# Expert weights in chunks of 2 MB with runs of 16 KB, in a ring of 8 instead of 16

### Which function is being tuned?

```python
def moe_ffn(h, router_w, router_b, w_in, b_in, w_out, b_out):
    logits = (h @ router_w + router_b).astype(jnp.float32)
    top_val, top_idx = lax.top_k(logits, TOP_K)          # 4 of 32
    gates = jax.nn.softmax(top_val, axis=-1)
    ...
    def expert_block(args):
        xblk, e = args
        hc = xblk @ w_in[e] + b_in[e]                    # 1024 -> 2048
        glu, lin = hc[:, :D_FF], hc[:, D_FF:]
        glu = jnp.minimum(glu, SWIGLU_LIMIT)
        lin = jnp.clip(lin, -SWIGLU_LIMIT, SWIGLU_LIMIT)
        act = glu * jax.nn.sigmoid(SWIGLU_ALPHA * glu) * (lin + 1.0)
        return act @ w_out[e] + b_out[e]                 # 1024 -> 1024
    ...
```

### What was edited?

A chunk is now 2 MB: 256 rows of one expert's up-projection, or 512 rows of one expert's down-projection, with neighbouring rows (two or four) in one partition, so that each partition reads 16 KB in one run. The ring has 8 slots, the same memory. Since the rows of a step are now every second (or fourth) row, `pack` and `turn` take columns with that stride, and a copy of the gains in the same order is made at the start. The preloads at the start are regrouped.

```diff
-CHUNK_F = 2048
-RING = 16
-JOB_CHUNKS = 2 * KD + KD
+ROWS_IN, ROWS_OUT = 2, 4
+CHUNK_F = ROWS_IN * 2 * F
+RING = 8
+IN_CHUNKS = 2 * KD // ROWS_IN
+JOB_CHUNKS = IN_CHUNKS + 2 * KD // ROWS_OUT
...
-EXTRA = 4
+EXTRA = 2
...
-                if r < 2 * KD:
+                if r < IN_CHUNKS:
                     k, e = divmod(r, 2)
-                    src = moe_w_in[0, bass.ds(quad * EPI + 2 * job + e, 1), k * P:(k + 1) * P, :]
-                    dst = buf.rearrange("p (a f) -> p a f", a=1)
-                    src = src.rearrange("a p f -> p a f")
+                    rows = slice(k * ROWS_IN * P, (k + 1) * ROWS_IN * P)
+                    src = moe_w_in[0, bass.ds(quad * EPI + 2 * job + e, 1), rows, :]
+                    src = src.rearrange("a (p b) f -> p a (b f)", b=ROWS_IN)
                 else:
-                    k = r - 2 * KD
-                    src = moe_w_out[0, bass.ds(quad * EPI + 2 * job, 2), k * P:(k + 1) * P, :]
-                    src = src.rearrange("a p d -> p a d")
-                    dst = buf.rearrange("p (a d) -> p a d", a=2)
-                sp.dma_start(dst, src).then_inc(full, 16)
+                    k, e = divmod(r - IN_CHUNKS, 2)
+                    rows = slice(k * ROWS_OUT * P, (k + 1) * ROWS_OUT * P)
+                    src = moe_w_out[0, bass.ds(quad * EPI + 2 * job + e, 1), rows, :]
+                    src = src.rearrange("a (p b) d -> p a (b d)", b=ROWS_OUT)
+                sp.dma_start(buf.rearrange("p (a f) -> p a f", a=1), src).then_inc(full, 16)
...
-            sp.wait_ge(bias_split, 1)
-            fill_ring(5, 0, 5)
             for b in range(2):
                 sp.wait_ge(w_low_ready, UNITS * (GV + b + 1))
                 load_w_out(b)
             sp.wait_ge(units_used, UNITS * 6)
-            for slot in range(5):
+            sp.wait_ge(bias_split, 1)
+            for slot in range(3):
                 fill_ring(slot, 0, slot)
             sp.wait_ge(gla_summed, 2)
             sp.wait_ge(att_psum, 2)
-            for slot in range(6, 12):
+            for slot in range(3, 6):
                 fill_ring(slot, 0, slot)
+            sp.wait_ge(att_mixed, 1)
+            fill_ring(7, 0, 7 + RING)
+            sp.wait_ge(mix_psum, 4)
             fill_extra(0)
+            fill_ring(6, 0, 6 + RING)
             sp.wait_ge(glaT_psum, 2)
-            fill_extra(2)
-            sp.wait_ge(att_mixed, 1)
-            for slot in range(14, RING):
-                fill_ring(slot, 0, slot + RING)
-            sp.wait_ge(mix_psum, 4)
+            sp.wait_ge(h2_ready, 2)
             fill_extra(1)
-            for slot in range(12, 14):
-                fill_ring(slot, 0, slot + RING)
-            sp.wait_ge(h2_ready, 2)
-            fill_extra(3)
...
-                    g = gains[:, G2 + 4 * n:G2 + 4 * n + 4].unsqueeze(2)
+                    g = gains[:, G2ROW + 4 * n:G2ROW + 4 * n + 4].unsqueeze(2)
...
+                    rows, b = divmod(c, ROWS_IN)
+                    cols = slice(rows * ROWS_IN * P + b, (rows + 1) * ROWS_IN * P, ROWS_IN)
...
-                                            h2_parts[i][:, t, c * P:(c + 1) * P], pick[a][:, t, :],
+                                            h2_parts[i][:, t, cols], pick[a][:, t, :],
...
-                    c = a * JOB_CHUNKS + 2 * k
-                    arrived(it, c, first)
-                    arrived(it, c + 1, first)
+                    rows, b = divmod(k, ROWS_IN)
+                    c = a * JOB_CHUNKS + 2 * rows
+                    if b == 0:
+                        arrived(it, c, first)
+                        arrived(it, c + 1, first)
                     for n in (0, 2, 1, 3):
                         for e in range(2):
+                            f = b * 2 * F + n * GROUP
                             ins = pe.matmul(bank[n][64 * e:64 * e + 64, :], xeT[a][:, k, 64 * e:64 * e + 64],
-                                            chunk(c + e, first)[:, n * GROUP:(n + 1) * GROUP],
+                                            chunk(c + e, first)[:, f:f + GROUP],
                                             start=False, stop=(k == KD - 1), skip_group_check=True)
-                            if n == 3 and (e == 0 or k < KD - 1):
+                            if b == ROWS_IN - 1 and n == 3 and (e == 0 or k < KD - 1):
                                 ins.then_inc(chunks_used, 1)
...
-                        ins = pe.transpose(bank[4 + hf][:, i * P:(i + 1) * P], act_t[:, hf, i * P:(i + 1) * P], ident[:, :])
+                        ins = pe.transpose(bank[4 + hf][:, i * P:(i + 1) * P], act_t[:, hf, i::ROWS_OUT], ident[:, :])
...
-                    c = a * JOB_CHUNKS + 2 * KD + k
-                    arrived(it, c, False)
+                    rows, b = divmod(k, ROWS_OUT)
+                    c = a * JOB_CHUNKS + IN_CHUNKS + 2 * rows
+                    if b == 0:
+                        arrived(it, c, False)
+                        arrived(it, c + 1, False)
                     for dh in range(2):
                         for e in range(2):
-                            f = e * D + dh * GROUP
+                            f = b * D + dh * GROUP
                             ins = pe.matmul(bank[6 + dh][64 * e:64 * e + 64, :], actT[:, k, 64 * e:64 * e + 64],
-                                            ring[:, c % RING, f:f + GROUP], start=False, stop=(k == KD - 1),
+                                            ring[:, (c + e) % RING, f:f + GROUP], start=False, stop=(k == KD - 1),
                                             skip_group_check=True)
+                            if b == ROWS_OUT - 1 and dh == 1 and (e == 0 or k < KD - 1):
+                                ins.then_inc(chunks_used, 1)
```

More of the change, by code:

```diff
@@ L42 @@
 ITERS = NE // EPI
-CHUNK_F = 2048
-RING = 16
-JOB_CHUNKS = 2 * KD + KD
+SPARE_F = 2048
+ROWS_IN, ROWS_OUT = 2, 4
[3 more added lines that the diff above has]
+JOB_CHUNKS = IN_CHUNKS + 2 * KD // ROWS_OUT
 ITER_CHUNKS = PAIRS * JOB_CHUNKS
-EXTRA = 4
+EXTRA = 2
 FIRST_EXTRA = RING - EXTRA
@@ L70, in sem @@
             return ctx.enter_context(nc.semaphore(name))
-        with nc.sbuf_tensor("split_parts", [P, 5 * CHUNK_F], F32R) as split_parts:
+        with nc.sbuf_tensor("split_parts", [P, 5 * SPARE_F], F32R) as split_parts:
             parts = split_parts[:, :]
@@ L90, in build @@
         pair_first = sb("pair_first", [P, NE // 2])
-        gains = sb("gains", [P, 19])
+        gains = sb("gains", [P, 19 + KD])
         w_router = sb("w_router", [P, KD, NE])
@@ L140, in build @@
         params = part(area, o + 6784, P)
+        row_gains = area[32:36, o + 6528:o + 6784]
         spare = ring[:, :, :].rearrange("p s f -> p (s f)")
-        A0 = 6 * CHUNK_F
+        A0 = 6 * SPARE_F
         scores = [part(spare, A0, AH, P), part(spare, A0 + 1024, AH, S)]
@@ L149, in build @@
         square = part(spare, A0 + 11264, 2 * GROUP)
-        b_in_raw = part(spare, 5 * CHUNK_F, 2 * D)
+        b_in_raw = part(spare, 5 * SPARE_F, 2 * D)
         b_out_raw = part(area, o + 4096, D)
         bias_rest = part(area, o + 5120, D)
-        w_buf = [part(spare, (12 + 2 * (g % 2)) * CHUNK_F, KD, GROUP) for g in range(6)]
-        w_out_sb = part(spare, 12 * CHUNK_F, KD, D)
-        extra = [part(area, at, CHUNK_F) for at in (2048, 0, 11264, 9216)]
+        w_buf = [part(spare, (12 + 2 * (g % 2)) * SPARE_F, KD, GROUP) for g in range(6)]
+        w_out_sb = part(spare, 12 * SPARE_F, KD, D)
+        extra = [part(area, at, CHUNK_F) for at in (0, 9216)]
         glu_c = part(area, 0, 2, GROUP)
@@ L230, in build @@
         y_psum, y_ready, comb_psum, comb_added = map(sem, ("y_psum", "y_ready", "comb_psum", "comb_added"))
-        G1, G2, GN, GQ, GK = 0, KD, 2 * KD, 2 * KD + 1, 2 * KD + 2
+        G1, G2, GN, GQ, GK, G2ROW = 0, KD, 2 * KD, 2 * KD + 1, 2 * KD + 2, 2 * KD + 3
         block = ctx.enter_context(nc.Block())
@@ L306, in _ @@
             sp.dma_start(params[8:16, :], norm2_g[0].rearrange("(k p) -> k p", p=P)).then_inc(params_in, 16)
+            sp.dma_start(row_gains, norm2_g[0].rearrange("(k n) -> k n", k=4)).then_inc(params_in, 16)
             sp.dma_start(params[16:17, :], gla_norm_g).then_inc(params_in, 16)
@@ L697, in _ @@
             dve.wait_ge(params_turned, 1)
-            dve.tensor_copy(gains[:, KD:], bank[7][:, KD:19]).then_inc(gains_ready, 1)
+            dve.tensor_copy(gains[:, KD:G2ROW], bank[7][:, KD:G2ROW])
+            dve.tensor_copy(gains[:, G2ROW:], bank[6][:, 0:KD]).then_inc(gains_ready, 1)
             low_parts(2)
@@ L1021, in _ @@
             project(AQ)
-            pe.wait_ge(params_in, 16 * 6)
-            pe.transpose(bank[7][:, 0:19], params[0:19, :], ident[0:19, 0:19]).then_inc(params_turned, 1)
+            pe.wait_ge(params_in, 16 * 7)
+            pe.transpose(bank[7][:, 0:19], params[0:19, :], ident[0:19, 0:19])
+            for b in range(ROWS_IN):
+                ins = pe.transpose(bank[6][:, b:KD:ROWS_IN], row_gains[:, b::ROWS_IN], ident[32:36, 32:36])
```

(13 more changed lines are left out.)

### What did one profiled run look like?

The page is one execution under the profiler, slowest core; times in us unless marked ns, Lnnn a source line. Parts: engine busy times, 40 slices in busy tenths (PEclk is TensorE's granted clock), DMA queues, the critical chain, the costliest instruction groups (busy, mean ns, idle before and its releaser), DMA issues.

```text
span 1099.1 us, 12637 instructions
## 1 busy us (share of the span) xinstructions
PE 968.0 (88%) x4818; PEld 417.5 (38%) x4851; DVE 260.4 (24%) x507; ACT 142.9 (13%) x246; POOL 32.2 (3%) x36
## 2 busy tenths in 40 slices
PE   7798989989998999789987989699978998798967
PEld 5687554333333333233422333233323332233322
DVE  5656261112111211020201220121101220122011
ACT  6367140000000000000100000000001000000000
POOL 2710000000000000000000000000000000000000
PEclk9899989999999999989999999999998999999998
DMA  9556969899999999999999999999999999999995
GB/s 271 182 192 239 392 251 410 356 411 421 411 420 413 421 416 418 418 416 421 413 422 412 422 413 422 415 419 418 417 420 415 421 414 421 413 421 416 419 418 229
DMA packets 84581, 424.87 MB, mean 387 GB/s; under 512 B 8810, under 2 KB 10892, under 8 KB 51692
## 3 DMA queue, kind: packets, MB, share of 16 engines
q1 hardware_dynamic: 84540, 424.54, 95.6%
q10 hardware_dynamic: 16, 0.00, 0.0%
HBM read 423.47 MB, written 1.05 MB: 386 GB/s over the span
## 4 chain that ended last, share of the span: by engine, by line
PE 41%; SPq 30%; DMA 16%; DVE 6%; issue 4%; ACT 2%; DVEq 0%; ACTq 0%
SPq L292 28%; DMA ring<-in_moe_w_in_dram 15%; PE bank L1266 14%; PE bank L1305 13%; PE bank L1151 3%; PE bank L1016 2%; PE bank L1216 2%; PE bank L1320 2%; DMA ring<-in_w_in_dram 2%; DVE area L948 1%; DVE area L946 1%; DVE acc L957 1%; DVE split_parts L663 1%; PE bank L1248 1%; PE bank L1282 1%
## 5 line engine op out<-in xcount | busy, mean ns | idle before, releaser
L1266 PE MATMUL bank<-ring,area 128*64 128x512 f32 x2016 | 446.1, 595 | 54.9 <-DMA ring<-in_moe_w_in_dram 53.2
L1266 PEld LDWEIGHTS bank<-ring,area 128*64 128x64 f32 x2016 | 148.4, 137 | 344.3 <-issue 342.2
L1305 PE MATMUL bank<-ring,area 128*64 128x512 f32 x1024 | 231.6, 611 | 0.0
L1305 PEld LDWEIGHTS bank<-ring,area 128*64 128x64 f32 x1024 | 73.7, 142 | 153.4 <-issue 153.4
L940 DVE TENSOR_SCALAR area<-bank 128x512 f32<-128x512 f32 x32 | 22.1, 691 | 454.1 <-PE bank L1266 454.1
L957 DVE TENSOR_TENSOR acc<-bank,acc 128x512 f32<-128x512 f32 x64 | 39.7, 682 | 289.9 <-PE bank L1320 289.9
L627 ACT ACTIVATE area<-area 128x512 f32<-128x512 f32 x32 | 20.2, 630 | 590.2 <-DVE area L940 590.2
L1016 PE MATMUL bank<-split_parts 128*128 128x512 f32 x288 | 72.1, 411 | 8.8 <-DVE split_parts L663 8.6
L1016 PEld LDWEIGHTS bank<-split_parts 128*128 128x128 f32 x288 | 56.6, 199 | 21.8 <-DVE split_parts L663 5.7
L1320 PE MATMUL bank<-area 128*128 128x512 f32 x128 | 59.2, 605 | 0.0
L1216 PE MATMUL bank<-area 128*128 128x128 bf16 x768 | 46.6, 221 | 12.5 <-DVE area L924 12.5
(11 more groups left out here) (185 smaller groups left out, 363.5 us busy)
## 6 DMA issues: line engine op xcount, KB each, us to landing
ring<-in_moe_w_in_dram SPq DMA_DIRECT2D x252, 1024.0 KB, 22.5
ring<-in_moe_w_out_dram SPq DMA_DIRECT2D x128, 1024.0 KB, 19.1
ring<-in_w_in_dram SPq DMA_DIRECT2D x5, 2048.0 KB, 13.4
ring<-in_w_out_dram SPq DMA_DIRECT2D x2, 2048.0 KB, 8.0
area<-in_moe_w_in_dram SPq DMA_DIRECT2D x4, 1024.0 KB, 10.3
ring<-in_w_in_dram SPq DMA_DIRECT2D x4, 512.0 KB, 7.1
acc<-in_x_dram SPq DMA_DIRECT2D x2, 512.0 KB, 3.9
ring<-in_rel_bias_dram SPq DMA_DIRECT2D x1, 1024.0 KB, 11.1
```

Of the source, the lines that this page charges most:

```text
L1266: ins = pe.matmul(bank[n][64 * e:64 * e + 64, :], xeT[a][:, k, 64 * e:64 * e + 64], chunk(c + e, first)[:, n * GROUP:(n + 1) * GROUP], sta ...
L1305: ins = pe.matmul(bank[6 + dh][64 * e:64 * e + 64, :], actT[:, k, 64 * e:64 * e + 64], ring[:, c % RING, f:f + GROUP], start=False, stop=( ...
```

### How fast was the old version?

| what | value |
|---|---|
| time, median of 3 | 1102.2 us (1100.5 to 1102.49) |
| profiled execution, span from first to last instruction | 1099.1 us |
| TensorE matmul busy | 968.0 us (88%) |
| VectorE, ScalarE busy | 260.4 us, 142.9 us |
| time of packets on the weights' queue, share of 16 engines | 95.6% |
| bytes read from HBM | 423.47 MB |

### What was predicted before the run?

From about 200 us on the transfers were taken to bound the kernel. Minus 10 to minus 24 us, plus 7.7, gave minus 2 to minus 16; leaning to the larger packets, it predicted 1089 us, range 1079 to 1103.

### Faster or slower?

Faster: a run takes 1.3% less time than it did.

The kernel takes 1087.65 us (median of 4, 1086.36 to 1088.83) against 1101.77 us of the kernel before, measured beside it (median of 4): a ratio of 0.9866, 95% interval 0.9847 to 0.9886, 14.1 us less. The profiled execution took 1087.73 us with a span of 1085.5 us, 13.6 us less than the span before.

A forecast was written before the change was run, and what follows sets the result against it.

The forecast's parts named there:

- A fixed cost per packet, about 10 ns: In weight transfers: 8192 bytes take 311 ns of one engine, 4096 take 160, so about 10 ns are fixed.
- 24 us saved by the rate: All weight transfers: if a 16 KB run is one packet, 403 MB at 428 GB/s take 941 us, not 965.
- 4 us lost at the start: First refill and the one after the 190 to 200 us dry stretch each come some 3 us later.
- 3.7 us lost at the end: After the last up-projection chunks land, two row steps wait for that pair instead of one: 3.7 us more.
- The ring would not run dry in the steady part: Steady part: the ring still holds 16 MB, 40 us of transfers, against TensorE pauses near 10 us.
- The rival, 1113 us: 16 KB runs no faster than 8 KB or cut up, ring dry once per job; slower given 0.13.
- minus 10: Down-projection chunks only reach the others' rate: 134 MB at 421.5 instead of 408.75 GB/s, 10 us saved.
- plus 7.7: Cost of the coarser grain: about 4 us at the start and 3.7 us at the end.
- plus 16: Coarse ring runs dry at the turn of each of 16 jobs, 1 us each.

### Why was the prediction right?

The main cause: from about 210 us on the sixteen DMA engines are full, so the last up-projection weights land as soon as their bytes are through, and longer runs carry the same bytes in fewer packets, at 428 instead of 417 GB/s. The change took 14.1 us off (1101.77 to 1087.65 us). With the large chunks kept and the short runs of 8 and 4 KB put back the kernel took 1109.74 us. So the long runs are worth 22.1 us, and the coarse grain costs 8.0 (5 to 11 by the 95% interval).

**A fixed cost per packet, about 10 ns (right).** The prediction read it from two rates of the kernel before, 421.5 GB/s at runs of 8 KB and 408.75 at 4 KB. It forecast 428 for 16 KB, if such a run is one packet. The packet count after the change shows that it is one, and the rate is 428. A packet takes 16 engines times its bytes over the rate:

| run | GB/s at full engines | ns per packet on one engine | 9.6 ns + 150.7 ns per 4096 bytes |
|---|---|---|---|
| 2 KB | 387 | 84.7 | 84.9 |
| 4 KB | 408.75 | 160.3 | fitted |
| 8 KB | 421.5 | 311.0 | fitted |
| 16 KB | 428 | 612.5 | 612.4 |

The two fitted points forecast the two others within 0.3%. Taken in neighbouring pairs (twice the shorter packet less the longer one) the fixed part comes out as 9.1, 9.6 and 9.5 ns; a rate read 1 GB/s too high or too low moves it by up to 1 ns. The 2 KB point is the kernel before with nothing but the down-projection's runs halved: 16.6 us more. The size of a transfer does not do it. Transfers of 2 MB with short runs moved 418 GB/s on average, and transfers of 1 MB with 8 KB runs throughout moved 422. Nor was it the two experts in one transfer: 2 MB of one expert in runs of 4 KB still flowed at 408 to 413. The runs don't tell whether the 10 ns arise in the engine or on its way to the memory.

The slope of that line alone, 150.7 ns per 4096 bytes, would be 435 GB/s. The Trainium skill, "DMA: Bandwidth & Descriptors", section "Where 436 GB/s comes from", gives 435.2 GB/s as the ceiling of the sixteen ports into SBUF, and the slope agrees with it. The same section says that for loads from HBM a limit near 358 GB/s binds; the Trainium skill's section "Measured" on that page gives 425 GB/s for a core that streams alone, and about 358 where both cores of an HBM domain stream. Here a kernel on one core drew 428, so that limit did not bind, and the measurement decides. The section "Why small descriptors are slow" of that page of the Trainium skill tells of an overhead of about 3 cycles per packet, which at the 850 MHz that the page gives for the fabric is an estimate of 3.5 ns. What is measured here is nearer 10.

**24 us saved by the rate (the mechanism right, the size 2 us too large).** The sum took all 403 MB at the new rate. But the last 8 MB, the down-projection of the last job, flow after the last up-projection chunks have landed and are not on the path, and the first 35 MB or so flow while the engines still pause for other reasons. Some 359 MB are left; by the prediction's own rates they save 22 us, and at the measured 428 against 418 GB/s (averages from 210 to 1040 us, large chunks with long and with short runs) 20 us. Timed, it was 22.1 us. Of these the down-projection's step from 4 KB to 16 KB gave 12.5 us (with it put back alone the kernel took 1100.1 us), and the up-projection's from 8 KB to 16 KB 9.6 us.

**4 us lost at the start (right).** A slot comes free after two or four row steps, not one, so the refills start later. The prediction expected each of them some 3 us later. The first refill of the ring was issued at 164.7 us instead of 163.3, only 1.4 us later; but TensorE began the first up-projection at 157.6 us instead of 159.6 in that execution, so against TensorE's own work the delay was 3.4 us, one row step. That earlier beginning is not shown to come from the change: with the same preloads two other kernels began at 159.0 and 160.8 us. With short runs and large chunks the last up-projection chunks landed 3.8 us later than in the kernel before. Between 200 and 210 us only 274 GB/s flowed, where it had been 400, and up to 210 us 1.7 MB fewer had come, an estimate of 4 us at 418 GB/s.

**3.7 us lost at the end (right in kind, 1 us too small).** The last pair of chunks holds two row steps: 32 matmuls, 7.11 us, follow its landing where 16, 3.67 us, did. That is 3.4 us. Another 1.2 us came with the turn and the down-projection behind it, whose 64 matmuls took 15.6 us instead of 14.7. The first of these down-projections, with the granted clock at full speed throughout, took 13.95 us in both kernels. At the end the granted clock fell to 0.50 in both, the lower level of 1.2 GHz, each time after TensorE had paused 2.2 us for the gate's work on VectorE: before, from 1073.0 to 1076.3 us, and after the change from 1057.2 to 1063.8 us, twice as long. The last down-projection took 15.6 us with short runs and large chunks as well, so the strided columns that the long runs need are not the reason. Why the clock stayed low for longer is not settled.

**The ring would not run dry in the steady part (right).** Eight slots of 2 MB hold as much as sixteen of 1 MB. The engines stayed full from 210 to 1040 us with large chunks and either length of run (mean busy share 1.01 and 1.02). TensorE's wait for up-projection chunks even fell, from 53.2 us in 43 waits to 35.5 us in 22.

**The rival, 1113 us.** It needed both runs of 16 KB that flow no faster than those of 8 KB, or are cut up, and a ring that runs dry once in each of 16 jobs, 1 us each. Neither happened. Its price doesn't come out of the timed 1102 us: minus 10, plus 7.7, plus 16 is about 1116; 1113 is what these terms make of the profiled span of 1099.1 us. Runs no faster than 8 KB alone would have given an estimate of 1103 us: 1109.74 less the 6.7 us that runs of 8 KB in the down-projection took off the kernel before.

Minus 22.1 for the runs and plus 8.0 for the grain are both measured from the same 1109.74 us, so that they add up to the timed minus 14.1 is no check. The checks are the rates above, and the chain: the last up-projection chunks landed 18.2 us sooner and 4.6 us more followed them, 13.6 us of the span. The prediction had minus 24 plus 7.7, which is 1086 us from 1102; it named 1089, leaning to the larger packets without taking all of their gain. So the two terms were right in kind and near in size, and that 1089 lies within 2 us of 1087.65 is in part luck.

### What carries over to other kernels?

When the DMA engines are full, look at the GB/s of short windows, not at the busy share. If the rate changes with the tensor that flows, compare the lengths of the contiguous runs: two rates give a cost per packet, and with it a forecast for other lengths (here 9.6 ns beside 151 ns per 4 KB, borne out from 2 to 16 KB). Put neighbouring rows into one partition to lengthen the runs; the matmul doesn't care which rows form a step, as long as its other operand takes the same ones. Price the grain apart from the rate: a larger chunk costs once at the first refill and once behind the last landing (about 4 and 3.4 us here). Smaller chunks in these two places might keep both small; that was not tried.

### What was not expected of the hardware?

A run of 16 KB goes as a single packet by the profile's count (24,696 packets of 8 KB or more for 24,576 runs), and the cost line holds from 2 KB to 16 KB without a kink: 84.7, 160.3, 311.0 and 612.5 ns. Each transfer also brings 16 packets under 512 B of its own (192 transfers fewer, 3,068 such packets fewer), yet halving the number of transfers moved the average rate only from 417 to 418 GB/s.
